# Attention stage: a recurrence's projections issued in eighths of a tile over the softmax steps, its parts in another order

## Time and profile before

| | |
|---|---|
| time, median of 3 runs | 2650.7 us (2641.77 to 2654.47) |
| the profiled execution: its time, its span | 2646.08 us, 2644.8 us |
| busy share of the span: TensorE, weight loads, VectorE, ScalarE, GpSimd | 96%, 76%, 62%, 48%, 11% |
| mean granted TensorE clock | 0.972 |
| chain that ended last, by engine | TensorE 82%, VectorE 8%, ScalarE 4%, DMA 3%, waiting for nothing seen 1%, GpSimd 1% |

### The profile page before, as it was taken

The page is one execution under the profiler, slowest core; times in us unless marked ns, Lnnn a source line. Parts: engine busy times, 40 slices in busy tenths (PEclk is TensorE's granted clock), DMA queues, the critical chain, the costliest instruction groups (busy, mean ns, idle before and its releaser), DMA issues.

```text
span 2644.8 us, 31047 instructions
## 1 busy us (share of the span) xinstructions
PE 2527.6 (96%) x12216; PEld 2019.9 (76%) x12216; DVE 1651.4 (62%) x2232; ACT 1259.7 (48%) x1780; POOL 298.1 (11%) x256
## 2 busy tenths in 40 slices
PE   6999999998999699999999999999999998999999
PEld 4877777687777478888888788888887666888887
DVE  3576767778457689999999865344434555443442
ACT  2424343444444478888888763222343444422221
POOL 0010202112223111111111020000121000100000
PEclk8999999999999799999999999999999789999999
DMA  7324252432554299999999823332332000223322
GB/s 261 108 72 168 92 180 68 166 96 98 174 207 135 79 330 362 369 353 368 379 362 356 319 74 101 93 109 82 104 101 72 32 32 32 96 86 98 104 83 76
DMA packets 145322, 428.17 MB, mean 162 GB/s; under 512 B 21329, under 2 KB 35921, under 8 KB 144017
## 3 DMA queue, kind: packets, MB, share of 16 engines
q1 hardware_dynamic: 119136, 377.43, 40.9%
q0 software_dynamic: 13072, 23.49, 2.6%
q10 hardware_dynamic: 12960, 25.17, 2.6%
HBM read 415.53 MB, written 35.65 MB: 171 GB/s over the span
## 4 chain that ended last, share of the span: by engine, by line
PE 82%; DVE 8%; ACT 4%; DMA 3%; issue 1%; POOL 1%; SPq 0%; ACTq 0%; DVEq 0%; POOLq 0%
PE bank L626 17%; PE bank L628 17%; PE bank L627 17%; PE bank L1123 5%; PE bank L1125 5%; PE bank L1124 5%; PE bank L1107 2%; PE bank L1105 2%; PE bank L1106 2%; DVE HLB L318 2%; ACT HLB L307 1%; PE bank L1094 1%; PE bank L1403 1%; DMA tmp<-g_scratch 1%; DMA raw<-in_wg 1%
## 5 line engine op out<-in xcount | busy, mean ns | idle before, releaser
L318 DVE TENSOR_TENSOR HLB<-raw,HLB 128x1024 fp32r<-128x1024 f32 (+1 forms) x460 | 556.2, 1222 | 423.6 <-ACT HLB L307 421.8
L307 ACT ACTIVATE HLB<-raw 128x1024 fp32r<-128x1024 f32 (+1 forms) x468 | 471.0, 1018 | 335.1 <-PE bank L628 271.3
L626 PE MATMUL bank<-HTh,HLB 128*128 128x512 f32 (+1 forms) x1352 | 540.1, 399 | 11.5 <-DVE HLB L318 7.6
L628 PE MATMUL bank<-HTh,HLB 128*128 128x512 f32 (+1 forms) x1352 | 527.3, 390 | 0.0
L627 PE MATMUL bank<-HTl,HLB 128*128 128x512 f32 (+1 forms) x1352 | 524.3, 388 | 0.0
L626 PEld LDWEIGHTS bank<-HTh,HLB 128*128 128x128 f32 x1352 | 256.3, 190 | 83.8 <-issue 19.7
L628 PEld LDWEIGHTS bank<-HTh,HLB 128*128 128x128 f32 x1352 | 256.2, 189 | 56.0
L627 PEld LDWEIGHTS bank<-HTl,HLB 128*128 128x128 f32 x1352 | 256.6, 190 | 53.3 <-issue 1.4
L318 DVE TENSOR_TENSOR HLB<-more,HLB 128x1024 fp32r<-128x1024 f32 x210 | 249.7, 1222 | 14.1 <-ACT HLB L307 11.9
L307 ACT ACTIVATE HLB<-more 128x1024 fp32r<-128x1024 f32 x210 | 218.8, 1063 | 34.5 <-PE bank L1125 22.6
L1123 PE MATMUL bank<-HLB,XGh 128*128 128x512 f32 x512 | 206.0, 402 | 2.0 <-DVE XGl L2637 2.0
(11 more groups left out here) (542 smaller groups left out, 4187.4 us busy)
## 6 DMA issues: line engine op xcount, KB each, us to landing
raw<-in_f SPq DMA_DIRECT2D x120, 512.0 KB, 3.3
more<-in_eg SPq DMA_DIRECT2D x74, 512.0 KB, 5.7
more<-in_eu SPq DMA_DIRECT2D x71, 512.0 KB, 6.2
more<-in_ed SPq DMA_DIRECT2D x65, 512.0 KB, 5.5
raw<-in_ed SPq DMA_DIRECT2D x63, 512.0 KB, 5.8
raw<-in_eu SPq DMA_DIRECT2D x57, 512.0 KB, 6.3
raw<-in_eg SPq DMA_DIRECT2D x54, 512.0 KB, 5.8
raw<-in_wada SPq DMA_DIRECT2D x40, 512.0 KB, 4.0
```

The costliest lines, as they stand in the source:

```text
L307: self.nc.scalar.activation(hi, raw, ACT.Copy).then_inc(*self.w_hi.next(n))
L318: self.nc.vector.tensor_tensor(lo, raw, hi.bitcast(F32), ALU.subtract).then_inc(*self.w_lo.next(n))
L626: mm(bank, ah, bh, start=(start and i == 0), stop=False)
L628: ins = mm(bank, al, bh, start=False, stop=(stop and i == n - 1))
```

```diff
--- before.py
+++ after.py
@@ -1305,26 +1305,38 @@
                         if i % 2:
                             yield
 
-        def pe_recurrence():
+        CYCLE = (4, 3, 4, 3, 4, 3, 3)
+
+        def pe_projections():
+
             for h in range(4):
-                w = ring.take(pe, "w2in", 12 + h)
...
+                for name, c in (("f", 12), ("q", 8), ("g", 16)):
+                    w = ring.take(pe, "w2in", c + h)
+                    bank = psum.take(pe, (name, h))
+                    for k in range(8):
+                        ins = prod(bank[:, :], [(w.hi[:, k, :], w.lo[:, k, :], HTh[:, k, :], HTl[:, k, :])],
+                                   start=(k == 0), stop=(k == 7))
+                        if k == 7:
+                            ins.then_inc(*pe_out.next((name, h)))
+                            ring.done(w)
+                        yield
+
+        def pe_recurrence(m, projections):
+
+
+            at_, i = divmod(m, 7)
+            h = at_ - 1
+            if at_ < 4:
+                for _k in range(CYCLE[i]):
+                    next(projections)
+                if i == 3:
+                    psum.give(("f", at_), dve_out, ("fr", at_))
+                elif i == 6:
+                    psum.give(("q", at_), dve_out, ("qr", at_))
+            if h < 0:
+                return
+            if i == 0:
                 psum.give(("g", h), dve_out, ("gr", h))
-                yield
                 bank = psum.take(pe, ("att", h))
                 pe.wait_ge(*dve_out.when(("qd", h)))
                 pe.wait_ge(*dve_out.when(("kd", h)))
@@ -1333,7 +1345,7 @@
                 ins.then_inc(*pe_out.next(("att", h)))
                 psum.give(("att", h), dve_out, ("att", h))
                 pe_turn(("kwt", h), [KW[:, cols(c)] for c in range(4)], act_out, dve_out.when(("kw", h)))
-                yield
+            elif i == 1:
                 pe.wait_ge(*act_out.when(("kwt", h)))
                 b4 = [psum.take(pe, ("add", h, j)) for j in range(2)]
                 for c in range(8):
@@ -1342,7 +1354,7 @@
                        stop=True).then_inc(*pe_out.next(("add", h, c)))
                 for j in range(2):
                     psum.give(("add", h, j), dve_out, ("carried", h, 7))
-                yield
+            elif i == 2:
                 bank = psum.take(pe, ("rec", h))
                 pe.wait_ge(*dve_out.when(("att", h)))
                 for c in range(4):
@@ -1353,13 +1365,12 @@
                         mm(bank[:, cs], HV[:, c, cols(h)], ATT[:, cs], start=True, stop=False)
                         ins = mm(bank[:, cs], SS[cj], QD[:, cs], start=False, stop=True)
                 ins.then_inc(*pe_out.next(("rec", h)))
-                yield
+            elif i == 3:
                 bank = psum.take(pe, ("recsum", h))
                 pe.wait_ge(*act_out.when(("recsq", h)))
                 mm(bank[:, :], K("o128"), REC, start=True, stop=True).then_inc(*pe_out.next(("recsum", h)))
                 psum.give(("recsum", h), act_out, ("ln", "rec", h))
                 psum.give(("rec", h), dve_out, ("recn", h))
-                yield
 
         def pe_mix():
             pe_out.mark("mix")
@@ -1371,7 +1382,7 @@
                     next(turns[1])
             for _v in turns[1]:
                 pass
-            rec = pe_recurrence()
+            projections = pe_projections()
             for n in range(34):
                 if n < 32:
                     h, qt = n // 4, n % 4
@@ -1384,7 +1395,7 @@
                     psum.give(("s", n), dve_out, ("s", n))
                 if 0 <= n - 1 < 32:
                     m = n - 1
-                    next(rec, None)
+                    pe_recurrence(m, projections)
                     bank = psum.take(pe, ("pt", m))
                     pe.wait_ge(*dve_out.when(("p", m)))
                     for k in range(m % 4 + 1):
@@ -1405,8 +1416,6 @@
                     ins.then_inc(*pe_out.next(("o", m)))
                     if qt == 3:
                         psum.give(("o", h), dve_out, ("o", h))
-            for _r in rec:
-                pass
             pe_out.mark("mixed")
             for c in range(8):
                 w = ring.take(pe, "wo2", c)
@@ -1960,42 +1969,46 @@
                         if i % 2:
                             yield
 
-        def act_recurrence():
...
+        def act_recurrence(m):
+            at_, i = divmod(m, 7)
+            h = at_ - 1
+            if i == 0 and h >= 0:
                 act.wait_ge(*pe_out.when(("kwt", h)))
                 activation(KWT, psum[("kwt", h)][:, :].rearrange("p (t n) -> p t n", t=4), ACT.Copy).then_inc(
                     *act_out.next(("kwt", h)))
-                yield
...
+            elif i == 2 and at_ < 4:
+                ring.hi(act, "w2in", 12 + at_)
+            elif i == 3:
+                if h >= 0:
+                    act.wait_ge(*pe_out.when(("rec", h)))
+                    activation(REC, psum[("rec", h)][:, :], ACT.Square).then_inc(*act_out.next(("recsq", h)))
+                if at_ < 4:
+                    act.wait_ge(*dve_out.when(("fr", at_)))
+                    activation(FF, FF, ACT.Sigmoid).then_inc(*act_out.next(("f", at_)))
+                if h >= 0:
+                    act.wait_ge(*dve_out.when(("gr", h)))
+                    activation(HGB, HGB, ACT.Silu).then_inc(*act_out.next(("hg", h)))
+                act_logs()
+            elif i == 4:
+                if h >= 0:
+                    act.wait_ge(*pe_out.when(("recsum", h)))
+                    act_rsqrt(("rec", h), EX, psum[("recsum", h)][:, :], "eps6")
+                if at_ < 4:
+                    act.wait_ge(*dve_out.when(("ff", at_)))
+                    activation(GG, FF, ACT.Ln).then_inc(*act_out.next(("g", at_)))
+                    ring.hi(act, "w2in", 8 + at_)
+            elif i == 5 and at_ < 4:
+                act.wait_ge(*dve_out.when(("gsum", at_)))
+                if h >= 0:
+                    act.wait_ge(*dve_out.when(("mxr", h)))
+                activation(EX, GG, ACT.Exp).then_inc(*act_out.next(("ex", at_)))
+                if h >= 0:
+                    act.wait_ge(*pe_out.when(("kwt", h)))
+                activation(KD, GG, ACT.Exp, scale=-1.0).then_inc(*act_out.next(("kd", at_)))
+            elif i == 6 and at_ < 4:
+                act.wait_ge(*dve_out.when(("kws", at_)))
+                activation(KW, KW, ACT.Exp).then_inc(*act_out.next(("kwe", at_)))
+                ring.hi(act, "w2in", 16 + at_)
 
         def act_mix():
             act.wait_ge(*pe_out.when("mix"))
@@ -2012,7 +2025,6 @@
             activation(lw[:, 4:12], lw[:, 4:12], ACT.Exp).then_inc(*act_out.next("lw"))
             act.wait_ge(*dve_out.when("lb"))
             act.wait_ge(*pool_out.when(("qk", 7)))
-            rec = act_recurrence()
             for n in range(34):
                 if n < 32:
                     nk = (n % 4 + 1) * 128
@@ -2021,15 +2033,14 @@
                                accum_out=MS[n % 3][:, 2:3]).then_inc(*act_out.next(("p", n)))
                 if 0 <= n - 1 < 32:
                     m = n - 1
-                    next(rec, None)
+                    act_recurrence(m)
                     k = m % 4 + 1
                     act.wait_ge(*pe_out.when(("pt", m)))
                     if m > 1:
                         act.wait_ge(*pe_out.when(("o", m - 2)))
                     activation(PT[m % 2][:, 0:k, :], psum[("pt", m)][:, 0:k * 128].rearrange("p (k n) -> p k n", k=k),
                                ACT.Copy).then_inc(*act_out.next(("pt", m)))
-            for _r in rec:
-                pass
+            act_recurrence(32)
             act.wait_ge(*pe_out.when("mixed"))
             for c in range(8):
                 act.wait_ge(*dve_out.when(("o", 7) if c < 4 else ("mxr", 3)))
@@ -2829,66 +2840,69 @@
                         if i % 2:
                             yield
 
-        def dve_recurrence():
...
+        def dve_recurrence(m):
+            at_, i = divmod(m, 7)
+            h = at_ - 1
+            if i == 0 and h >= 0:
                 dve.wait_ge(*act_out.when(("kwe", h)))
                 tensor_tensor(KW, KW, FF, ALU.mult).then_inc(*dve_out.next(("kw", h)))
                 ring.lo(dve, "w2in", 16 + h)
-                yield
                 dve.wait_ge(*pe_out.when(("g", h)))
                 if h:
                     dve.wait_ge(*dve_out.when(("mxr", h - 1)))
                 tensor_tensor(HGB, psum[("g", h)][:, :], RN[:, :], ALU.mult).then_inc(*dve_out.next(("gr", h)))
+            elif i == 1 and h >= 0:
                 dve.wait_ge(*pe_out.when(("att", h)))
                 nc.vector.copy_predicated(ATT.rearrange("p (c n) -> p c n", c=4),
                                           K("hgm").bitcast(U32).unsqueeze(1).to_broadcast([128, 4, 128]),
                                           psum[("att", h)][:, :].rearrange("p (c n) -> p c n", c=4)).then_inc(
                     *dve_out.next(("att", h)))
```

(62 more changed lines are left out.)

## The result

The changed kernel takes 2641.0 us (median of 20 runs, 2637.13 to 2644.24), the kernel before 2651.5 us (20 runs, 2639.9 to 2660.25). The ratio is 0.9964, 95% interval 0.9953 to 0.9974: 0.36% faster, about 10 us, where 24 us were forecast.

A forecast was written before the change was run, and what follows sets the result against it. TensorE at half clock was taken to bound each head's second half, and the cross-engine chain part of the first. A 48 us limit less 24 us gave 24 us of gain: 2627 us, range 2606 to 2648.

The forecast's parts named there:

- An outcome within 0.5% of the kernel before: Whole kernel: time nearly unchanged, chance 0.23; faster by over 0.5% had 0.70, slower 0.07.
- the sum: Attention stage: 48 us limit less 24 us, from about 14 us of TensorE idle time and 10 us for the end.
- The clock falls after TensorE was almost idle for 3 us, and half clock bounds the second half of a head: Each head's second half: clock drops from 2.4 to 1.2 GHz, returns about 17 us later; granted clock averages 0.64.
- The limit of the gain: Four heads of the attention stage: 8.6 us of clock and 3.3 us of idle time each, 48 us in all.
- 4 to 5 us of idle time left in each of three heads: Heads' fourth and fifth steps: TensorE idle behind ScalarE's table loads and VectorE's weight-tile wait, about 14 us in all.
- nothing for the clock behind that idle time: Three heads: about 14 us charged as TensorE idle time, with no added term for a clock fall behind it.
- the case in which nothing is gained: ScalarE's fourth step idles TensorE until the clock falls in every head and the end: 2664 us; slower had chance 0.07.
- 10 us for a slower end: Final five steps: the last head's recurrence runs without projections, where the clock may fall again, costing 10 us.

## Why the prediction was wrong

The prediction said 2627 us, 24 us faster; the changed kernel took 2641.0 us, 10 us faster (ratio 0.9964, 0.9953 to 0.9974). An outcome within 0.5% of the kernel before had been given a chance of 0.23. The direction was right, and so was the place of the gain, TensorE's clock; the sum left out that the same thing goes on happening in the changed kernel.

In what follows a stop is a stretch in which TensorE waits for another engine. The attention stage is told as four heads, each the stretch of seven turns that begins with the first projection of one head of the recurrence, and an end behind the fourth. Clock loss is TensorE's busy time times what was missing to full clock. All these are from one profiled execution of each kernel.

**The main cause of what was measured.** In sum the gain is TensorE's clock. Over the attention stage the clock loss fell from 31.2 to 19.2 us, and the stage became 9.9 us shorter; TensorE's idle time was 20.1 us before and 20.3 us after (in the heads it went up from 11.7 to 16.1 us, in the end down from 8.4 to 4.2 us). The clock now falls once in every head, because TensorE stops for 3.1 to 3.6 us in every head, but it comes back after 6 to 7 us. In the kernel before it fell in three of the four heads and came back after 24, 17 and 17 us. The difference is what follows the stop: now projection matmuls do, while in the kernel before there were none until the next head began. Two runs on the kernel before bear this out. With eight extra wide matmuls in each of the three turns behind the stop the stretches at half clock shrank from 24, 17 and 17 us to 10, 7 and 7 us. With extra matmuls put into the stop behind the SiLU's table loads the clock did not fall in heads 2 and 3, and the kernel took 2635.4 instead of 2652.1 us.

The gain is uneven. Head 1 became 9.6 us shorter, heads 2 and 3 became 3.7 us shorter each, and head 4 and the end became 3.5 and 3.6 us longer. Head 1's part has an open end: the clock of the kernel before fell there behind two waits for VectorE, 0.73 and 2.13 us, which ended when the SiLU's first table load had only just begun; with the table loads taken out the old order had the same two waits and kept full clock. How often the clock falls behind them is not known.

**Where the rest of the expected gain went: into a new stop.** The change took away the stop behind the SiLU's table loads (2.63, 2.28 and 1.91 us in heads 2 to 4) and made another, in the fifth of a head's seven turns. By then ScalarE has run a sigmoid, a SiLU and three table loads of 1.28 us in one row; the reciprocal root and the logarithm follow, and last it makes the high half of a weight tile. VectorE waits 4.4 us for this before it makes the low half, then does two pieces of the recurrence. Only behind these comes what TensorE waits for: in heads 2 and 3 the softmax's normalization, in head 4 a bank that one of the two pieces sets free. With the two halves of that tile moved one turn later, and nothing else, the changed kernel took 2623.7 us, 17.3 us less; the clock did not fall in heads 2 to 4, and the heads were 14.6 us shorter (the rest lies in the end, where the clock stayed up behind nearly the same waits, which is not explained). With the sigmoid and the SiLU replaced so that no table load is left it took 2631.4 us, and the clock fell in head 4 alone of these three. So neither the loads nor the tile make the stop alone: without the loads it was short enough for the clock to stay up in two of these three heads, without the tile in all three.

The steps of the prediction, one by one:

- *The clock falls after TensorE was almost idle for 3 us, and half clock bounds the second half of a head.* Right for heads 2 and 3: with no table load left, the old order hardly waited there for the transposed keys, ran those halves at 1.00 and took 2630.2 us, 22.3 us less. Not all of that is owed to the loads, for the reason given for head 1. And a stop does not always bring the clock down: in head 4 it stayed at 1.00 behind 1.91 us.
- *The limit of the gain: 12 us a head, for four heads 48 us.* Too large. One head's rows were multiplied by four, but the fourth head of the kernel before ran at a clock of 1.00. Idle time and clock loss of the four heads were 11.7 + 28.8 = 40.5 us.
- *4 to 5 us of idle time left in each of three heads, about 14 us.* The size was about right, 4.0, 4.0 and 5.0 us, 13.0 in all, and so was the place: 3.3, 3.4 and 3.6 us of them are the new stop. The first head had another 3.1 us, at the start of the stage, which the sum did not have: TensorE's first transposes wait there for VectorE, and ahead of them stand four eighths of a projection where the kernel before had a whole one.
- *The step that failed: nothing for the clock behind that idle time.* The sum charged the stop by its length alone, although the prediction itself said that the clock falls after 3 us of idling. It had the fall in every head only as the case in which nothing is gained. It happened in every head, at 2.9 to 3.3 us each, 12.4 us together, and was paid for: with extra matmuls in the stop of heads 2 to 4 and in the end the clock stayed up there, and the changed kernel took 2634.5 us, 6.5 us less, although it had 68 matmuls more.
- *10 us for a slower end.* Too large: the end went from 18.54 to 22.17 us, 3.6 us longer, at a mean clock of 0.67. This error, 6.4 us, and that of the limit, 7.5 us, nearly cancel, which is luck.

With the measured sizes the sum closes: 40.5 us of limit less 16.1 us of idle time and 12.4 us of clock loss that stay is 12.0 us. The heads became 13.5 us shorter in fact, as TensorE's work in them (busy time at full clock) is 1.5 us less, 143.9 us instead of 145.4 us; in the end it is more, 11.1 us instead of 7.8 us. Less 3.6 us for the end this is 9.9 us.

The Trainium skill, "ScalarE: Activation LUTs", section "Table sets: the hidden batching unit", tells to batch activation calls by table set and not by function. The change follows this in part: the attention stage has three table loads fewer, 14 instead of 17, yet TensorE's idle time stayed at 20 us. By the runs here the place counts as well as the number: in the new order moving a weight tile, with every load kept, gave 17.3 us, and taking every load away gave 9.6 us.

Open: why the clock fell behind a stop in one kernel and not behind the same stop in another; whether a whole projection in the first turn would take away the stop at the start of the stage; and what the end would take in another order. None of these was tried. How much of the changed kernel's order is worth keeping is not settled either: with no table load left the old order's stage took 178.6 us and the new one's 184.6 us.

## What to carry to other kernels

A wait of TensorE costs more than its length where the clock falls behind it: read the granted clock in windows of 1 to 3 us before and behind each stop, and charge the stop with the stretch at half clock that follows. When pieces are spread over turns, look at what each engine's in-order list puts ahead of the next softmax step; weight-tile work that TensorE does not need yet belongs in a turn with slack, as moving one tile shows (17.3 us of the kernel's time, 14.6 us of them seen in the heads). Check every repetition before one is multiplied: here one head in four had no loss to give back. And where a clock falls in one profile and not in another, look for the same stop in both before the difference is put down to the change.

## What was not expected of the hardware

- Similar stops ended differently. In the kernel before TensorE's wait for the transposed keys was 2.63 us in head 2, 2.28 us in head 3 and 1.91 us in head 4; the clock fell behind the first two and stayed at 1.00 behind the third.
- The same stop ended differently in two kernels. In head 1 of the old order TensorE waited 0.73 and 2.13 us for VectorE, with 0.66 us of matmuls between, and the clock fell; with no table load left it waited 0.72 and 2.13 us in the same place, and the clock stayed at 1.00. These are single executions, so whether the kernel or chance made the difference is open.
- In the second head of the kernel before the granted clock stayed at 0.50 from about 2107 to 2124 us, although TensorE's records filled 3.00 us of every 3 us from 2109 us on; with eight extra matmuls of 512 columns in each of the three turns behind the stop it was back after 7 us. The Trainium skill, "TensorE: Matmul & The Clock Gate", section "What's actually happening", calls the throttled state the default, which activity releases. The run with the extra matmuls agrees, 7 us instead of 17; the busy records of the kernel before alone would have let one expect the clock back earlier.
- Projections are not the only work behind which the clock came back: in the end of the kernel before it was at 0.50 for some 7 us, to about 2226 us, and behind the last scores only the transposes and outputs of the softmax ran there.
- The same matmuls kept a full clock that had not fallen: with no table load left the second halves of all heads ran at 1.00 with no projections in them.
- A table load took 1.28 us, and the activation behind it began 1.30 us after the load's start (2090.69 to 2091.99); no further gap is seen around it in the trace.
